# Attention over cached pages: two sequences at a time, and an output projection with the weights stationary

## The diff under test

- Sequences go in pairs p = 0 to 3. Sequence 2p writes partitions 0 to 63 of a bank, 2p + 1 partitions 64 to 127, so that the 64 stationary columns of the one lie in the lower half of the array's columns and those of the other in the upper half. The products of the two alternate. For the cached scores the two sequences take different banks, for the new keys and the values the same bank.
- Softmax, the transposes of the probabilities and of the result, and the copies behind them work on 128 partitions and so once for two sequences.
- Two transposed caches are kept (`ckTs`): ScalarE copies the even sequence's pages, VectorE the odd one's, over three banks in turn (3, 4, 5). `KP` of both lie side by side, so that one transpose turns both.
- The next pair's 8 pages are transposed in pieces between the steps of this pair: 3 before the probabilities, 1 before the values, 4 after them.
- The queries are written per sequence when they are projected (`qlat` [4, sequence, head, token], two copies in place of one), so `qls` and `qrs2` go.
- The loop of two turns is written out. The loads of a pair's pages alternate between its sequences; `cache_full` is split by halves of the pages.
- In the output projection 128 columns of `W` stand still and 32 columns of `accT` stream; the result comes as columns, so that `sv` and the 16 transposes go.

```diff
-    m.qlat = at("qlat", o, [4, HM, NS])
+    m.qlat = at("qlat", o, [4, BS, HM, TS])
...
+    m.ckTs = (m.ckT, at("ckT1", oW + 36 * K, [4, PAST]))
+    m.acc = at("acc2", oW + 52 * K, [512])
...
-    sp.wait_ge(m.spv_mm, 6)
+    sp.wait_ge(m.spv_mm, 3)
...
+    for p in range(BS // 2):
...
+        elif p == 1:
+            sp.wait_ge(m.patt_out, 8)
+        else:
+            sp.wait_ge(m.spv_mm, p - 1)
...
+    def cache_t(p, pages):
...
+                if x == 0 and n >= 2:
+                    pe.wait_ge(m.sa_bc, 8 * p + n - 1)
+                if x == 1 and n >= 1:
+                    pe.wait_ge(m.sa_ac, 8 * p + n)
+                for k in range(4):
+                    last = tr(ps[:, 3 + (2 * n + x) % 3, 128 * k:128 * k + 128], ck[:, n, 128 * k:128 * k + 128], 128)
...
+            for k in range(5):
+                for x in range(2):
+                    out, key = keys(x, k)
+                    last = mm(out, q[x][k], key, k == 0, k == 4)
...
+                return (ps[64 * x:64 * x + 64, c, :],
+                        m.ckTs[x][:, k, at] if k < 4 else m.kpT[64 * x:64 * x + 64, at])
...
+        for n in range(NPG + 1):
+            for x in range(2):
+                out, at = ps[64 * x:64 * x + 64, 7, :], slice(64 * x, 64 * x + 64)
+                if n < NPG:
+                    last = mm(out, m.PT[:, n, at], m.CK[2 * (p % 2) + x][:, n, :], n == 0, False)
...
+    cache_t(0, range(8))
+    scores(0)
+    for p in range(BS // 2):
+        more = p + 1 < BS // 2
+        if more:
+            cache_t(p + 1, range(0, 3))
+        probs_t(p)
+        if more:
+            cache_t(p + 1, range(3, 4))
+        values(p)
+        if more:
+            cache_t(p + 1, range(4, 8))
+        acc_t(p)
+        if more:
+            scores(p + 1)
...
-            last = mm(ps[0:NS, h // 4, 128 * c:128 * c + 128], m.accT[:, i, h, :], m.W[:, j, 128 * h:128 * h + 128],
-                      i == 0 and c == 0, i == 3 and c == 3)
+            last = mm(ps[:, 4, NS * h:NS * h + NS], m.W[:, j, 128 * h:128 * h + 128], m.accT[:, i, h, :],
+                      i == 0 and h == 0, i == 3 and h == HM - 1)
...
-    A(m.sv[0:NS, :], ps[0:NS, 0:4, :].rearrange("p b n -> p (b n)"), ACT.Copy).then_inc(m.sv_done, 1)
+    A(m.Ah[:, :, SEQ:NT], ps[:, 4, :].rearrange("p (h t) -> p h t", h=HM), ACT.Copy).then_inc(m.atth_done, 1)
...
-        V.tensor_copy(m.qlat[:, :, 2 * i:2 * i + 2, :],
-                      ps[:, 4, 0:256].rearrange("p (h k n) -> p k h n", h=2, k=4)).then_inc(m.kv_ev, 1)
+        for h in range(2):
+            last = V.tensor_copy(m.qlat[:, :, :, 2 * i + h, :],
+                                 ps[:, 4, 128 * h:128 * h + 128].rearrange("p (k b t) -> p k b t", k=4, b=BS))
+        last.then_inc(m.kv_ev, 1)
```

More of the change, by code:

```diff
@@ L1063, in tensor_program @@
     last.then_inc(m.ckn_tr, 1)
[L1065 to L1109, removed]
+    def cache_t(p, pages):
+        both = m.CK[2 * (p % 2)], m.CK[2 * (p % 2) + 1]
+        for n in pages:
+            if n % 4 == 0:
+                pe.wait_ge(m.cache_full[2 * (p % 2) + n // 4], 256 * (p // 2) + 256)
+            for x, (ck, done) in enumerate(zip(both, (m.sa_ta, m.sa_tb))):
+                if x == 0 and n >= 2:
[4 more added lines that the diff above has]
+                    last = tr(ps[:, 3 + (2 * n + x) % 3, 128 * k:128 * k + 128], ck[:, n, 128 * k:128 * k + 128], 128)
+                last.then_inc(done, 1)
+            if n % 4 == 0 and p + n:
+                pe.wait_ge(m.sa_kpc, 2 * p + n // 4)
+            last = tr(ps[:, 6, 128 * (n % 4):128 * (n % 4) + 128], m.KP[p % 2][:, n, :], 128)
+            if n % 4 == 3:
+                last.then_inc(m.sa_tk, 1)
@@ new lines, in probs_t, with values @@
+    def probs_t(p):
+        pe.wait_ge(m.sa_e, p + 1)
+        for half, done in enumerate((m.sa_pt, m.sa_pt2)):
+            for n in range(4 * half, 4 * half + 4):
+                last = tr(ps[:, half, 128 * (n % 4):128 * (n % 4) + 128], m.sc8[:, 128 * n:128 * n + 128], 128)
+            if half:
+                last = tr(ps[0:NS, 2, 0:128], m.sc8[:, PAST:PAST + NS], 128)
+            last.then_inc(done, 1)
+    def values(p):
+        pe.wait_ge(m.sa_ptc, p + 1)
+        pe.wait_ge(m.sa_nt, p + 1)
+        if p:
+            pe.wait_ge(m.sa_av, p)
+        for n in range(NPG + 1):
+            for x in range(2):
+                out, at = ps[64 * x:64 * x + 64, 7, :], slice(64 * x, 64 * x + 64)
+                if n < NPG:
+                    last = mm(out, m.PT[:, n, at], m.CK[2 * (p % 2) + x][:, n, :], n == 0, False)
+                else:
+                    last = mm(out, m.PTn[0:NS, at], m.ckn[0:NS, :], False, True)
+        last.then_inc(m.spv_mm, 1)
@@ L1110, in values, with acc_t @@
+    def acc_t(p):
+        pe.wait_ge(m.sa_av, p + 1)
+        for k in range(4):
+            last = tr(ps[:, 2, 128 * k:128 * k + 128], m.acc[:, 128 * k:128 * k + 128], 128)
         last.then_inc(m.sa_at, 1)
     pe.wait_ge(m.ckn_done, BASE["ckn_done"] + 1)
[L1112 to L1121, removed]
+    pe.wait_ge(m.sa_q, 1)
+    cache_t(0, range(8))
@@ L1439, in scalar_program @@
     A(m.ckn[0:NS, :], ps[0:NS, 3, :], ACT.Copy).then_inc(m.ckn_done, 1)
[L1441 to L1459, removed]
-            A(m.sc8[0:64, 0:PAST], ps[0:64, 0:2, :].rearrange("p b n -> p (b n)"), ACT.Exp, bias=w[:, 2:3],
-              scale=MLA_SCALE, accum_out=w[:, 3:4])
-            A(m.sc8[0:64, PAST:], m.nsc[0:64, :], ACT.Exp, bias=w[:, 2:3], scale=MLA_SCALE, accum_out=w[:, 4:5]
[L1463 to L1467, removed]
@@ L2024, in vector_program, with keys_t @@
-    own.loop(2, 16, samples)
+        for half in range(2):
+            rows = m.qrs[64 * half:64 * half + 64]
+            last = V.tensor_copy(rows.rearrange("p b (k g) t -> p b k g t", g=2)[:, :, :, g, :], x)
+    last.then_inc(m.sa_q, 1)
+    def keys_t(p, pages):
+        for n in pages:
+            dve.wait_ge(m.sa_tb, 8 * p + n + 1)
+            V.tensor_copy(m.ckTs[1][:, :, 128 * n:128 * n + 128],
+                          ps[:, 3 + (2 * n + 1) % 3, :].rearrange("p (k n) -> p k n", k=4)).then_inc(m.sa_bc, 1)
+            if n % 4 == 3:
+                h = n // 4
+                dve.wait_ge(m.sa_tk, 2 * p + h + 1)
+                V.tensor_copy(m.kpT[:, 512 * h:512 * h + 512], ps[:, 6, :]).then_inc(m.sa_kpc, 1)
@@ new lines, in vector_program @@
+    keys_t(0, range(8))
+    for p in range(BS // 2):
+        more = p + 1 < BS // 2
+        w = m.mx8[:, p % 2, :]
+        dve.wait_ge(m.sa_s, p + 1)
+        V.reduce_max(w[:, 0:1], ps[:, 0:2, :].rearrange("p b n -> p (b n)"), AX.X)
+        for x in range(2):
+            r, c0 = slice(64 * x, 64 * x + 64), NS - TS - 4 * (2 * p + x)
+            last = TT(m.nsc[r, :], ps[r, 2, 0:NS], new[r, c0:c0 + NS], ADD)
+        own.after(last)
+        own.after(V.reduce_max(w[:, 1:2], m.nsc[:], AX.X))
+        own.after(TT(w[:, 0:1], w[:, 0:1], w[:, 1:2], MAX))
+        TS2(w[:, 2:3], w[:, 0:1], -MLA_SCALE, None, MUL).then_inc(m.sa_m, 1)
+        if more:
+            keys_t(p + 1, range(0, 3))
+        dve.wait_ge(m.sa_e, p + 1)
+        own.after(TT(w[:, 5:6], w[:, 3:4], w[:, 4:5], ADD))
+        V.reciprocal(w[:, 6:7], w[:, 5:6]).then_inc(m.sa_r, 1)
+        dve.wait_ge(m.sa_pt2, p + 1)
+        V.tensor_copy(m.PT[:, 4:8, :].rearrange("p n r -> p (n r)"), ps[:, 1, :])
+        V.tensor_copy(m.PTn[0:NS, :], ps[0:NS, 2, 0:128]).then_inc(m.sa_nt, 1)
+        if more:
+            keys_t(p + 1, range(3, 8))
+        dve.wait_ge(m.sa_at, p + 1)
+        at = ps[:, 2, :].rearrange("p (k x h t) -> p k x h t", k=4, x=2, h=HM)
+        for x in range(2):
+            b = 4 * (2 * p + x)
+            last = V.tensor_copy(m.accT[:, :, :, b:b + 4], at[:, :, x, :, :])
+        last.then_inc(m.sa_acc, 1)
```

170 lines of the change are left out of this document (83 added, 87 removed).

## The program it belongs to

```
q_lat = einsum('bthn,chn->bhtc', q_nope, w_uk) * MLA_SCALE
s     = einsum('bhtc,bkc->bhtk', q_lat, ck) + einsum('bhtr,bkr->bhtk', q_rot, kp)
pr    = softmax over the 1024 cached keys and the new ones (causal)
acc   = einsum('bhtk,bkc->bhtc', pr, ck)
o     = einsum('bhtc,chv->bthv', acc / l, w_uv)
mix   = o.reshape(B, L, H * V_HEAD) @ w_o
```

## Baseline

| | |
|---|---|
| median of three runs | 3608.51 us (3607.86 to 3623.83) |
| span of the profiled execution | 3618.2 us |
| its own time | of the three runs only that of 3623.83 us is longer than the span |
| busy share of the span | PE 90%, PEld 83%, DVE 45%, ACT 32%, POOL 4% |
| attention over pages | 2246.3 to 2506.9 us, 260.6 us |
| output projection up to the product with `w_o` | 2506.9 to 2529.3 us, 22.4 us |

### One profiled run, no edit

The page is one execution under the profiler, slowest core; times in us unless marked ns, Lnnn a source line. Parts: engine busy times, 40 slices in busy tenths (PEclk is TensorE's granted clock), DMA queues, the critical chain, the costliest instruction groups (busy, mean ns, idle before and its releaser), DMA issues.

```text
span 3618.2 us, 54195 instructions
## 1 busy us (share of the span) xinstructions
PE 3264.6 (90%) x22046; PEld 3005.8 (83%) x22046; DVE 1618.7 (45%) x1742; ACT 1148.5 (32%) x1129; POOL 134.7 (4%) x147
## 2 busy tenths in 40 slices
PE   5999659979999999999887877888999999999987
PEld 4998537669999999999887854334999999999987
DVE  4655345645444444444555322111554444444444
ACT  2333411113333333343342223221333333423333
POOL 2000000002000000000010000000100000000002
PEclk9999856679999999999998866998999999999998
DMA  4545200115455555555443211214555555555542
GB/s 127 162 129 154 92 12 25 49 48 166 151 164 166 168 164 162 163 165 168 130 137 105 68 53 30 76 52 114 154 153 163 163 164 166 168 163 162 164 138 85
DMA packets 454679, 456.20 MB, mean 126 GB/s; under 512 B 22217, under 2 KB 440074, under 8 KB 453981
## 3 DMA queue, kind: packets, MB, share of 16 engines
q1 hardware_dynamic: 454608, 455.23, 41.1%
HBM read 446.97 MB, written 8.22 MB: 126 GB/s over the span
## 4 chain that ended last, share of the span: by engine, by line
PE 84%; DVE 7%; ACT 4%; issue 3%; DMA 1%; SPq 0%; POOL 0%; ACTq 0%; DVEq 0%; POOLq 0%
PE ps L1154 81%; PE ps L1161 2%; ACT Wh L1184 2%; DVE Wl L1508 1%; DVE acc L1605 1%; DVE Al L1531 0%; DVE TT L1781 0%; DMA W<-in_w_in_a 0%; DVE kpT L2007 0%; SPq L466 0%; ACT sc L1427 0%; DMA gw<-in_lru_wi 0%; DVE hT L1535 0%; POOL ssacc L2061 0%; ACT ckT L1454 0%
## 5 line engine op out<-in xcount | busy, mean ns | idle before, releaser
L1508 DVE TENSOR_TENSOR Wl<-W,Wh 128x2048 fp32r<-128x2048 f32 (+2 forms) x408 | 910.3, 2233 | 1114.9 <-ACT Wh L1184 1099.1
L1184 ACT ACTIVATE Wh<-W 128x2048 fp32r<-128x2048 f32 (+2 forms) x408 | 758.1, 1860 | 1227.8 <-PE ps L1154 1208.5
L1154 PE MATMUL ps<-Ah,Wh 128*128 128x288 f32 x3344 | 991.4, 296 | 33.3 <-DVE Wl L1508 27.9
L1154 PE MATMUL ps<-Al,Wh 128*128 128x288 f32 x3344 | 990.0, 296 | 0.0
L1154 PE MATMUL ps<-Ah,Wl 128*128 128x288 f32 x3344 | 990.0, 296 | 0.0
L1154 PE MATMUL ps<-Bh,Wh 128*128 128x288 f32 x2704 | 799.2, 296 | 11.5 <-DVE Bl L1822 10.3
L1154 PE MATMUL ps<-Bh,Wl 128*128 128x288 f32 x2704 | 799.9, 296 | 0.0
L1154 PE MATMUL ps<-Bl,Wh 128*128 128x288 f32 x2704 | 799.9, 296 | 0.0
L1154 PEld LDWEIGHTS ps<-Ah,Wh 128*128 128x128 f32 x3344 | 629.9, 188 | 38.2 <-DVE Wl L1508 27.8
L1154 PEld LDWEIGHTS ps<-Al,Wh 128*128 128x128 f32 x3344 | 630.5, 189 | 0.5
L1154 PEld LDWEIGHTS ps<-Ah,Wl 128*128 128x128 f32 x3344 | 629.8, 188 | 0.3
(11 more groups left out here) (392 smaller groups left out, 2679.7 us busy)
## 6 DMA issues: line engine op xcount, KB each, us to landing
W<-in_w_up SPq DMA_DIRECT2D x128, 1024.0 KB, 5.6
W<-in_w_down SPq DMA_DIRECT2D x128, 1024.0 KB, 5.3
W<-in_w_in_a SPq DMA_DIRECT2D x48, 1024.0 KB, 5.4
W<-in_w_ple_gate SPq DMA_DIRECT2D x32, 1024.0 KB, 5.3
W<-in_w_out_a SPq DMA_DIRECT2D x16, 1024.0 KB, 5.4
CK<-in_cache_ckv SPq DMA_DIRECT2D x64, 256.0 KB, 2.5
W<-in_w_o_c SPq DMA_DIRECT2D x16, 1024.0 KB, 5.4
W<-in_w_ukv SPq DMA_DIRECT2D x12, 1024.0 KB, 5.6
```

Of the source, the lines that this page charges most:

```text
L1154: return m.nc.tensor.matmul(out, w, x, start=start, stop=stop)
L1184: last = A(x, w, ACT.Copy)
L1508: last = TT(low, w, f(high), SUB)
```

## On the chip

The edit saved 3.6% of the run time.

The changed kernel takes 3484.85 us (median of four, 3481.06 to 3496.43), the kernel before, on the same chip, 3613.79 (median of four). The ratio is 0.9644, with a 95% interval of 0.9626 to 0.9662: 129 us less. Forecast were 3498 and 111 less. The 3498 was taken off the median of three runs, 3608.5; with the fourth it is 3613.8, so the gain missed by 18 us and the time by 13.

The account below looks back on a forecast made before the run. TensorE was taken as the bound, with gaps. Attention 261 to 150.5 us is 110.5 less, the rest 0.3: 111 off the median 3608.5 gives 3498; likeliest range 3470 to 3516, 8 in 10 3469 to 3552.

Parts of the forecast that it names:

- The overlap of the halves: Scores and values: an even and an odd mm together cost 1.06 us, between 0.86 (full overlap) and 1.71 (none).
- exposure of 0.10 per change of half: Scores and values: weight loads for two streams stand partly uncovered, two exposures of 0.10 us per pair of mm.
- Rival 2: Scores and values: halves overlap fully with no exposure, 3481 us, 3472 without low clocks; chance 0.71 together with the forecast.
- The rule on row groups: Scores and values, by the skill's rule: each load uncovered at 0.14 us, a pair of mm 1.14, some 6 more in all.
- Softmax and the order of the pages: Steady pair: next pages fill the softmax, values start at 6.05 us; later pages 4.1 and result transposes with wait 1.5.
- Low clocks: Page attention: one stay at the low clock per pair, as before the values, costing 1.7 us.
- Sum of the attention: Page attention: 23.9 + 3 x 35.6 + 19.8 = 150.5 us against 261, 110.5 less.
- The output projection: 128 passes at 0.12 us each: no change, at best 1.8 less; behind them a smaller copy, 1.3 less.
- The queries: Query projection: a copy of 0.425 us becomes two, TensorE waits for it in 7 of 8 cases: 1.0 more.
- Page loads: Page attention: 16 pages of a pair take 25.7 us of its 35.6; margin for the first half 2 to 3.
- Rival 3: Page loads become the bound, pairs 2 and 3 each waiting up to 16 us: 3530; chance 0.04.
- Rival 4: Scores and values: every change of half drains the array; at 0.45 us per change 26 slower, 3634; chance 0.02.

Follow-up runs that it names:

- kernel with pages not between: Changed kernel with all 8 page transposes of the next pair behind the values, none between scores and values: 3515.4 us, 0.9715 of before.
- The two swaps: Changed kernel with the old output projection: 3472.1 us, 0.9611 of before; kernel before with only the new projection: 3620.9 us, 1.0018.
- the passes with 128 columns: Changed kernel with each output projection pass streaming 128 columns of accT past the same W, eight small copies for two: 3481.1 us, 0.9637 of before.
- the kernel with longer loads: Changed kernel with a third, small, unused transfer added for each page: 3500.6 us, 0.9677 of before.

## Looking back

### Why the prediction was right, point by point

- **The overlap of the halves** (priced at 1.06 per pair of products, between 0.86 and 1.71) is complete: 0.86. The exposure of 0.10 per change of half isn't there: the row it was taken from shows a change of shape, which still costs its 0.14. That made values 8.1 us where 9.65 stood, scores 9.2 where 11.2, new keys 0.9 where 1.4. Rival 2, the same mechanism with no exposure, is what happened; it was held to differ only in size.
- **The rule on row groups.** The Trainium skill, TensorE: Matmul & The Clock Gate, section "The mechanism", says that a weight load overlaps a running product only when it goes to another row group. For column halves the trace does not agree: both loads of a step lie inside the running 0.43 us passes, in all rows of the array. With every load uncovered at 0.14 us, as the prediction priced it, values would have taken 9 x 1.14 = 10.3 us; they took 8.1.
- **Softmax and the order of the pages** was sized right: values were to start 6.05 us behind the scores and start at 6.1; the later pages with the result, 5.6 expected, took 5.4. The last pair, 19.8 expected, took 19.9.
- **Low clocks**: one stay per pair was assumed, 1.7 us. In the steady pairs there is none (the clock is 1.00 from 2258 to 2341 us); only the first pages and the last values have one. The kernel with pages not between, where TensorE stands idle for 3.7 us ahead of the transposes of the probabilities, has one in every pair, at 2.4 us.
- **Sum of the attention**: 150.5 forecast, 131.8 measured. The 19 us are 3 x (1.6 + 2.0 + 0.5 + 1.7), and 1.5 up to the end of the first scores.
- **The output projection** is the step that failed. The prediction said "no change, at best 1.8 less", with 0.11 to 0.12 per weight load, from rows at or near full clock, and took that clock for granted. The passes started at it (0.11 each) and then stood at the low level, 0.20 each: 9.7 us more. The two swaps show that the loss belongs to this form of the product, and the passes with 128 columns that the weight loads alone do not make it. Why the clock falls with 32 streamed columns no run shows. Behind the passes the stage gave the 1.3 expected.
- **The queries**: the tile view of after reads:

```profile
L1997 DVE COPY qlat<-ps x16: 278/286/293, 2010.5 to 2090.3; 128x128 f32<-128x128 f32 x16
  PE ps L1193: 4.1, 7
```

TensorE's wait for the copies grew from 3.6 to 4.1 us: 0.5 more, not 1.0.
- **Page loads**: a margin of 2 to 3 us was expected in a pair of 35.6; with the pair at 29.8 it is nearly gone, as the kernel with longer loads shows. Rival 3 did not occur, but it is next in line.
- **Rival 4**, a drain at every change of half, is out: changes of half cost nothing.
- **Luck.** Attention 19 better, projection nearly 10 worse: two errors of opposite sign. In the trace the change gives 120 us against 111 forecast; without the projection's loss it would have been 130. The 129 between the medians are 9 more than the 120, within the scatter of the whole times.

### What to carry to other kernels

Where a product has 64 or 32 stationary columns, put the products of independent items in different column parts and issue them in alternation; for the halves, one item after the other gave no overlap at all. Fill the idle time of a softmax with the next item's preparation, which paid twice here, in the gap and in the clock after it. After swapping the operands of a small product, read the granted clock of its stage and not only the busy share: with 128 stationary and 32 streamed columns this one was busy all the time and ran mostly at half the clock.

### What the hardware showed that I had not expected

- Four quarters of the array's columns work at once in fp32: 128 passes of 128 columns in 3.7 us, 14.2 one after the other.
- TensorE without a gap for 25 us (busy 25.2) sat at a granted clock of 0.55, with 128 stationary and 32 streamed columns; with 128 streamed it had 1.00.
- The clock can rise while TensorE does nothing but transposes. From 2229.47 to 2240 us TensorE does only page transposes in the changed kernel, and two windows of it read:

```profile
2231.00:2233.00 2.00, 2.00 (x12) 2.00 (x11) 0.69 (x1) 0.68 (x2) 0.00 (x0) 0.50 0.56 133
2235.00:2236.00 1.00, 1.00 (x11) 1.00 (x10) 0.71 (x2) 0.60 (x1) 0.00 (x0) 1.00 0.64 176
```

- A change of the shape of the products in use (128*64 to 64*64 and back) costs about 0.14 us each time, also with two streams (1.00 us from the `kpT` passes to the next ones, for two steps of 0.43).
